# A decode step with paged attention: sample 0's scores two to a step, and sample 1's keys and values loaded apart

## The chip, the cores and the metric

One Trainium2 chip, one of its cores. The metric is the device time of one execution in microseconds (us), lower is better. A core has a matrix engine (PE, its weight loads shown as PEld), a vector engine (DVE), a scalar engine (ACT), GpSimd (POOL) and SyncE (SP). SP and POOL each issue data transfers (DMA) from a queue of their own, in program order; an instruction that waits for a semaphore holds up all that stands behind it on its engine.

## The reference, cut to what matters

Two decoder layers run on one prompt of 512 tokens and on 8 samples of 8 new tokens each. The second layer is sparse attention. For each sample it reads 32 pages of 128 tokens from a cache through a page table, for compressed blocks, for selected blocks and for a window:

```python
def fetch(idx):
    ...
    return get(pk, ks_new), get(pv, vs_new)
...
kw_all = jnp.concatenate([win_k.astype(kw.dtype), kw], axis=1)
vw_all = jnp.concatenate([win_v.astype(vw.dtype), vw], axis=1)
o = nsa_attend(q, pos, gates, kc, vc, c_end, overlap, fetch, kw_all, vw_all, kw_pos)
```

The kernel computes selected attention densely: it scores all 32 pages of a sample and adds a large negative number to the blocks that were not selected. All of it is float32. The prompt goes through the same layer with its own keys and values.

## The kernel before

The part that matters is the third stage, from the last prompt attention to the end. Every engine runs an order written out by hand (`pe_third`, `act_third`, `dve_third`, `sp_third`, `pool_third`), and semaphores tie them together.

**The prompt's steps.** Prompt attention has 8 units of 9 steps (`SU` = 9, `U` = 72): one compressed step and eight tiles. PE's loop over `i` issues the scores of step `i`, the transposes of step `i - 2` and the values of step `i - 3`, with the samples' compressed attention as filler (`pe_fill`). In unit 7, steps 63 to 71, it also issues sample 0's scores over selected keys, `pe_scores(pe, 0, x)`: one group of four pages to a step for the groups 0 to 6 (`INSIDE` = 7). Group 7, the window's keys and the new keys follow in the three loops 72 to 74 (`i >= U`). DVE takes the scores out of PSUM in the same places (`dve_scores`, L2378).

**The samples' loops.** After that, for each sample n, PE multiplies a tile of the prompt's output weights (`pe_out_tile`, L2441) and then goes through the ten parts of sample n: transposes of its probabilities (`pe_turn`, L2313), products with its values (`pe_values`, L2332), and between them the scores of sample n + 1 (`pe_scores`, L2292; the new keys are L2296). So the keys of sample 1 are wanted during sample 0's loop, and its values during its own.

**The loads.** A sample has 8 groups of 4 pages. Each page is 128 rows of 2 KB: 1 KB of keys and 1 KB of values. SP loads one half of each group and POOL the other. For sample 0 the keys come first (`load_keys`, L2233) and then the values (`load_values`, L2243), in transfers of 128 KB; the values of group i go into the place that held the keys of group i, so that load waits for `scored >= i + 1`. For samples 1 to 7 one transfer of 256 KB brings a page's keys and values together (`load_kv`, L2256). Before each pair of groups the engine reads four page numbers into registers (`page_ids`, L1714). Then come the window's keys on SP (L2261) and its values on POOL (L2265), 512 KB each, and SP's output weight tile of 512 KB (L2491). The order in SP is

```python
for pair in range(NG // 2):
    load_values(sp, 0, 0, pair)
for n in range(1, NB):
    for pair in range(NG // 2):
        load_kv(sp, 0, n, pair)
    load_window_keys(sp, n)
```

and POOL's is the same with `load_window_values`.

**The homes.** From sample 1 on, keys go round 8 homes and values round 16. `ring[0]` to `ring[11]` are twelve areas of 1,024 columns, which the prompt's attention uses until late: `ring[0:4]` its four probability buffers `Pb`, `ring[4]` and `ring[5]` the compressed probabilities `pc`, `ring[6]` with the start of `ring[7]` their transposes `pcT`, `ring[8:11]` the transposed probabilities `PTb`, `ring[11]` the masks. `vv0` and `vv1` hold the prompt's values; `page_homes` hold sample 0's keys and then its values. `wait_keys_home` and `wait_values_home` say what each first use waits for: `("t", i, h)` is the prompt's transposes of step i, `("pv", i)` its values of step i, `scored` and `valued` count the groups of the samples.

Of the kernel before, what the change touches and what calls it, by code (L numbers as in the profile page):

```python
# [260 lines left out]
def build(nc, v):  # L261

    with ExitStack() as ctx:
# [1364 lines left out]
        U = len(steps)  # L1628
# [507 lines left out]
        page_homes = halves(cring_slots)  # L2136
        z0, z1, c0, c1, s0, s1, s2, s3 = page_homes
        vv0, vv1 = halves([vv_[:, 0:SLOT]])
        k_homes = ring[0:4] + [vv0, vv1, c0, s0]
        v_homes = [ring[5], ring[6], ring[7], ring[9], LAST_KEYS, z0, z1, c1] + [ring[8], ring[10], ring[11], ring[4], s1, s2, HEAD_KEYS, s3]  # L2140
        first_k, first_v = page_homes + [ring[4]], page_homes + [HEAD_KEYS]
        PTr = ph_[:, 0:3 * TP].rearrange("p (s n) -> p s n", s=3)
        top[0] = mark_end
# [12 lines left out]
        for at in range(NB * NL):  # L2156
            n, i = at // NL, at % NL
            for h in range(2):
                v_count[h][values_sem(n, i)] += 32 if i < NG else 16 * h
                v_total[h, n, i] = v_count[h][values_sem(n, i)]  # L2160
                if n and i < NG:
                    continue
                k_count[h][keys_sem(n, i)] += 32 if i < NG else 16 * (1 - h)
                k_total[h, n, i] = k_count[h][keys_sem(n, i)]
# [17 lines left out]
        def wait_keys_home(eng, n, i):  # L2182

            at = (n - 1) * NL + i
            if n == 0 and i < NG:
                eng.wait_ge(pe_c, PC_["pool", NB - 1, NG // 2 + i // 2])
            elif n == 0:
                eng.wait_ge(pe_a, PE3["t", 3 * SU, 0])
            elif at < 4:
                eng.wait_ge(pe_a, PE3["t", tile_step[at - 4], 1])  # L2190
            elif at < 6:
                eng.wait_ge(pe_a, PE3["pv", U - 1])
            elif at < KR:
                eng.wait_ge(valued, page_homes.index(k_homes[at]) + 1)
            else:
                eng.wait_ge(scored, ((at - KR) // NL + 1) * NJ + (at - KR) % NL + 1)

        def wait_values_home(eng, n, i):

            at = (n - 1) * NL + i  # L2200
            if n == 0 and i < NG:
                eng.wait_ge(scored, i + 1)
            elif n == 0:
                eng.wait_ge(pe_a, PE3["s", 4 * SU - 1])
            elif at < 4:
                eng.wait_ge(pe_a, PE3["t", tile_step[at - 4], 1])
                if at == 2:
                    eng.wait_ge(dve_c, DC_["sel", NB - 1])
            elif at == 4 or 8 <= at < 11:
                eng.wait_ge(pe_a, PE3["pv", U - 1])  # L2210
                if at == 10:
                    eng.wait_ge(dve_a, DV3["m", U - 1, 1])
            elif at == 11:
                eng.wait_ge(scored, NG + 1)
            elif at == 14:
                eng.wait_ge(valued, NJ)
            elif at < KS:
                eng.wait_ge(valued, page_homes.index(v_homes[at]) + 1)
            else:
                n0, i0 = (at - KS) // NL + 1, (at - KS) % NL  # L2220
                eng.wait_ge(valued, n0 * NJ + JS.index(i0) + 1)
# [14 lines left out]
        def load_values(eng, half, n, pair):  # L2236
            ids = page_ids(eng, 0, ((n * (NG // 2) + pair) * 2 + half) * GP)
            for d in range(2):
                i = 2 * pair + d
                wait_values_home(eng, n, i)  # L2240
                for j in range(2):
                    lo = (2 * half + j) * KVW
                    eng.dma_start(values_home(n, i)[:, lo:lo + KVW], page_of(ids[2 * d + j])[:, KVW:2 * KVW])\  # L2243
                        .then_inc(v_in[half][values_sem(n, i)], 16)

        def load_kv(eng, half, n, pair):
            ids = page_ids(eng, 0, ((n * (NG // 2) + pair) * 2 + half) * GP)
            for d in range(2):
                i = 2 * pair + d
                wait_keys_home(eng, n, i)  # L2250
                wait_values_home(eng, n, i)
                for j in range(2):
                    lo = (2 * half + j) * KVW
                    k, vals = keys_home(n, i)[:, lo:lo + KVW], values_home(n, i)[:, lo:lo + KVW]
                    both = bass.AP(k.tensor, k.offset, [list(k.ap[0]), [vals.offset - k.offset, 2], [1, KVW]])
                    eng.dma_start(both, page_of(ids[2 * d + j]).rearrange("p (x c) -> p x c", x=2))\  # L2256
                        .then_inc(v_in[half][values_sem(n, i)], 16)
# [5 lines left out]
        def load_window_values(pool, n):  # L2263
            wait_values_home(pool, n, NG)
            pool.dma_start(values_home(n, NG), v["win_kv"][n, :, HALF:2 * HALF]).then_inc(v_in[1][values_sem(n, NG)], 16)  # L2265

        def scores_bank(n, i):
            return i % 2 if n == 0 and i < INSIDE else 2 + i % 2

        def pe_scores(pe, n, i):  # L2270

            if i < NG:
                for h in range(2):
                    if n:
                        pe.wait_ge(v_in[h][values_sem(n, i)], v_total[h, n, i])
                    else:
                        pe.wait_ge(k_in[h][keys_sem(n, i)], k_total[h, n, i])
            elif i == NG:
                pe.wait_ge(k_in[0][keys_sem(n, NG)], k_total[0, n, NG])
            if n == 0 and i == INSIDE:  # L2280
                pe.wait_ge(dve_a, DV3["m", U - 1, 1])
            if n * NJ + i >= 2:
                pe.wait_ge(kept, n * NJ + i - 1)
            bank = ps[:, scores_bank(n, i), :]
            if i <= NG:
                for gp in range(2):
                    if i < NG:
                        keys = keys_home(n, i).rearrange("p (q c) -> p q c", q=GP)[:, :, gp * P:gp * P + P]
                        out = bank[gp * DH:gp * DH + DH].rearrange("p (q n) -> p q n", q=GP)
                    else:  # L2290
                        keys, out = keys_home(n, NG)[:, gp * TP:gp * TP + TP], bank[gp * DH:gp * DH + DH]
                    last = pe.matmul(out, qblk[:, gp, n, gp * DH:gp * DH + DH], keys, start=True, stop=True)  # L2292
            else:
                for x in range(2):
                    for gp in range(2):
                        last = pe.matmul(bank[gp * DH:gp * DH + DH, x * NS:x * NS + NS], qblk[:, gp, n, gp * DH:gp * DH + DH],  # L2296
                                         knew[:, 2 * x + gp, :], start=True, stop=True)
            last.then_inc(scored, 1)
# [17 lines left out]
        def pe_values(pe, n, at):  # L2316
            j = JS[at]
            pe.wait_ge(copied, n * NJ + at + 1)
            if n == 0 and j < NG:
                for h in range(2):  # L2320
                    pe.wait_ge(v_in[h][values_sem(0, j)], v_total[h, 0, j])
            if j == NG:
                pe.wait_ge(v_in[1][values_sem(n, NG)], v_total[1, n, NG])
            if at == 0:
                pe.wait_ge(*((combined, n) if n else (dve_a, DV3["o", 7])))
            pt = PTr[:, at % 3, :]

            def add(x, m, at_row, values, start, stop):

                for g in range(G):  # L2330
                    rows, o = slice(32 * g, 32 * g + 32), at_row + 32 * g
                    last = pe.matmul(ps[rows, OB, x * DH:x * DH + DH], pt[0:m, o:o + 32], values[:, g * DH:g * DH + DH],  # L2332
                                     start=start, stop=stop)
                return last

            if j == NG + 1:
                add(0, NS, 0, vv[0:NS, 4, 0:KVW], False, True)
                last = add(1, NS, P, vv[0:NS, 4, KVW:2 * KVW], True, False)
            else:
                for q in range(4):  # L2340
                    values = values_home(n, j)[:, q * KVW:q * KVW + KVW]
                    last = add(0 if j < NG else 1, P, q * P, values, j == 0 and q == 0, j == NG and q == 3)
            last.then_inc(valued, 1)
# [129 lines left out]
        def sp_third(sp):  # L2473
# [11 lines left out]
                load_values(sp, 0, 0, pair)  # L2485
            for n in range(1, NB):
                for pair in range(NG // 2):
                    load_kv(sp, 0, n, pair)
                load_window_keys(sp, n)
                sp.wait_ge(tile_done, n)  # L2490
                sp.dma_start(rows_all, v["out_tiles"][n]).then_inc(tile_in, 16)  # L2491
# [12 lines left out]
        def pool_third(pool):  # L2504
# [9 lines left out]
                load_values(pool, 1, 0, pair)  # L2514
            for n in range(1, NB):
                for pair in range(NG // 2):
                    load_kv(pool, 1, n, pair)
                load_window_values(pool, n)
            pool.wait_ge(win_out, 32 * NB)

# [2 lines left out]
        def pe_third(pe):  # L2523
            pe_rows_turn(pe, 0, 1)
            prompt_cmp_scores(pe, 1)
            for i in range(U + 3):
# [11 lines left out]
                    pe_fill(pe, i // SU + 1, i % SU, "b")  # L2538
                if 3 <= i < U + 3 and not values_first(i):
                    prompt_values(pe, i - 3)  # L2540
                if 0 <= i - (U - SU) < INSIDE:
                    pe_scores(pe, 0, i - (U - SU))
                if i >= U:
                    pe_scores(pe, 0, INSIDE + i - U)
                if i < U:
# [69 lines left out]
        def dve_third(dve):  # L2615
# [7 lines left out]
            for i in range(U + 4):  # L2623
# [11 lines left out]
                    prompt_cmp_max(dve, 1)  # L2635
                if i == 6:
                    prompt_cmp_probs(dve, 1)
                if 0 <= i - (U - SU) < INSIDE:
                    dve_scores(dve, 0, i - (U - SU))
                if U <= i < U + NJ - INSIDE:  # L2640
                    dve_scores(dve, 0, INSIDE + i - U)
            for n in range(NB):
# [164 lines left out]
```

## Time and profile before

| | |
|---|---|
| median of 3 runs | 1221.73 us (1216.88 to 1222.3) |
| the profiled execution, its own time | 1219.12 us |
| its span, first to last instruction | 1217.5 us |
| busy in the span: PE, DVE, ACT, POOL | 1160.9, 487.7, 424.7, 206.2 us |
| mean granted clock of PE | 0.976 |
| DMA over the span | 238.76 MB, mean 196 GB/s |

Times inside the profile count from the span's first instruction. Busy time of PE is modelled from pipelined instructions, so it tells where PE was not waiting, and not that it ran at its best. A DMA share of 1.00 means that the packets in flight add up to 16 engines' time. An idle gap stands in brackets with what ended it.

### The profile page before, as it was taken

The numbers are of one execution on the slowest core, as the hardware profiler recorded it, in microseconds if no ns is written. First come the engines' busy times: TensorE is split into PE (matmuls) and PEld (weight loads), VectorE is DVE, ScalarE is ACT, GpSimd is POOL, SyncE is SP. The second block draws the span as 40 slices with busy tenths as digits, with TensorE's granted clock in tenths as the row PEclk, the third lists the DMA queues.
The fourth block names the chain that finished last, engine by engine and source line by source line (L and its number), as shares of the span: only waits on it lengthen the run. The fifth ranks groups of instructions, "written<-read, shape, count | busy, mean of one in ns | idle before, by whom it ended". The sixth has DMA issues, their size and how long they took to land.

```text
span 1217.5 us, 25231 instructions
## 1 busy us (share of the span) xinstructions
PE 1160.9 (95%) x9077; PEld 740.8 (61%) x9077; DVE 487.7 (40%) x1500; ACT 424.7 (35%) x1079; POOL 206.2 (17%) x347
## 2 busy tenths in 40 slices
PE   3899999999989999999999999999999979999995
PEld 1677774666767757567777656655555434445552
DVE  1544032345441430202300666656667623433345
ACT  3322113233221321010110465666666434444442
POOL 0000000000000011112211222222223344433400
PEclk8899999999999999999989999999999999999998
DMA  9654435303036112225035756776676499999972
GB/s 378 288 208 173 159 134 203 139 1 139 1 155 214 69 69 74 74 74 194 8 107 181 274 200 227 272 273 225 241 259 219 139 357 357 356 356 353 355 260 79
DMA packets 97015, 238.76 MB, mean 196 GB/s; under 512 B 12794, under 2 KB 50812, under 8 KB 92540
## 3 DMA queue, kind: packets, MB, share of 16 engines
q1 hardware_dynamic: 73468, 164.95, 38.0%
q0 software_dynamic: 23424, 72.21, 17.0%
q8 instruction: 72, 1.18, 0.4%
q14 instruction: 51, 0.42, 0.1%
HBM read 227.57 MB, written 17.05 MB: 201 GB/s over the span
## 4 chain that ended last, share of the span: by engine, by line
PE 88%; DMA 6%; DVE 3%; SPq 1%; issue 1%; ACT 1%; DVEq 1%; ACTq 0%
PE ps L412 28%; PE ps L423 7%; PE ps L1252 5%; PE ps L2292 5%; PE ps L1892 5%; PE ps L2441 4%; PE ps L1756 4%; DMA wring<-in_weights 3%; PE ps L1796 3%; PE ps L1779 3%; PE ps L2332 3%; PE ps L2313 3%; DMA wring<-in_win_kv 1%; PE ps L1577 1%; PE ps L1928 1%; PE ps L394 1%
## 5 line engine op out<-in xcount | busy, mean ns | idle before, releaser
L412 PE MATMUL ps<-arena,wring 128*128 128x288 f32 x1408 | 364.0, 416 | 2.2 <-DMA wring<-in_weights 2.2
L412 PEld LDWEIGHTS ps<-arena,wring 128*128 128x128 f32 x1408 | 267.4, 193 | 85.9 <-issue 14.2
L1736 POOL DMA_DIRECT2D arena<-in_cmp_pages x128 | 71.4, 558 | 237.7 <-PE ps L1899 135.7
L423 PE MATMUL ps<-wring,arena 128*128 128x512 f32 x192 | 90.1, 604 | 0.0
L1827 DVE CUSTOM_DVE_ANT_0 wring<-ps,wring 128x128 f32<-128x128 f32 (+3 forms) x128 | 57.6, 488 | 72.0 <-PE ps L1756 71.7
L2378 DVE CUSTOM_DVE_ANT_1 arena<-ps,small 128x512 f32<-128x512 f32 x64 | 44.3, 693 | 97.1 <-PE ps L2292 97.1
L1819 ACT ACTIVATE wring<-ps 128x128 f32<-128x128 f32 (+3 forms) x128 | 49.1, 435 | 84.2 <-PE ps L1779 84.1
L1805 ACT ACTIVATE wring<-wring,arena 128x128 f32<-128x128 f32 (+3 forms) x128 | 70.6, 559 | 4.0 <-DVE arena L1827 4.0
L2354 ACT ACTIVATE arena<-arena 128x512 f32<-128x512 f32 (+1 forms) x88 | 56.9, 648 | 40.6 <-DVE arena L2394 40.6
L2365 ACT ACTIVATE arena<-ps 128x512 f32<-128x512 f32 x72 | 43.0, 597 | 80.7 <-PE ps L2313 80.7
L1892 PE MATMUL ps<-arena 128*32 128x256 f32 x1024 | 68.2, 382 | 0.0
L1252 PE MATMUL ps<-arena,wring 128*128 128x288 f32 x256 | 65.4, 419 | 2.4 <-DMA wring<-in_weights 2.4
L1494 ACT ACTIVATE arena<-ps 128x288 f32<-128x288 f32 x20 | 8.2, 412 | 154.8 <-PE ps L412 154.8
L1252 PEld LDWEIGHTS ps<-arena,wring 128*128 128x128 f32 x256 | 50.1, 196 | 16.5 <-DMA wring<-in_weights 2.5
L2441 PE MATMUL ps<-arena 128*128 128x512 f32 x128 | 57.9, 601 | 1.9 <-DVE arena L1877 1.9
L2313 PEld LDWEIGHTS ps<-fixed,arena 128*128 128x128 f32 x288 | 30.9, 141 | 40.1 <-ACT arena L2354 22.0
L423 PEld LDWEIGHTS ps<-wring,arena 128*128 128x128 f32 x192 | 34.0, 191 | 29.9 <-issue 29.6
L1756 PE MATMUL ps<-arena 64*128 64x512 f32 (+3 forms) x256 | 51.8, 482 | 0.2 <-ACT arena L1581 0.2
L1537 DVE SCALAR_TENSOR_TENSOR arena<-arena 128x576 f32<-128x576 f32 x12 | 9.1, 760 | 105.1 <-DMA arena<-arena 105.1
L1779 PEld LDWEIGHTS ps<-fixed,wring 128*128 128x128 f32 x320 | 35.7, 143 | 24.9 <-issue 22.4
L2256 POOL DMA_DIRECT2D arena<-in_kv_pages x56 | 39.5, 710 | 55.8 <-PE ps L2332 37.0
L1779 PE MATMUL ps<-fixed,wring 128*128 128x128 f32 x320 | 48.2, 282 | 0.4 <-DVE wring L1839 0.4
(391 smaller groups left out, 1622.7 us busy)
## 6 DMA issues: line engine op xcount, KB each, us to landing
wring<-in_weights SPq DMA_DIRECT2D x27, 2048.0 KB, 10.5
arena<-in_cmp_pages SPq DMA_DIRECT2D x128, 256.0 KB, 4.8
arena<-in_cmp_pages POOLq DMA_DIRECT2D x128, 256.0 KB, 5.8
wring<-in_kv_pages SPq DMA_DIRECT2D x56, 256.0 KB, 7.7
wring<-in_kv_pages POOLq DMA_DIRECT2D x56, 256.0 KB, 7.0
arena<-in_kv_pages POOLq DMA_DIRECT2D x56, 256.0 KB, 7.1
arena<-in_kv_pages SPq DMA_DIRECT2D x56, 256.0 KB, 11.4
out_win_k_out<-in_win_kv SPq DMA_DIRECT2D x8, 512.0 KB, 12.1
```

What stands on the lines that cost most here:

```text
L412: last = pe.matmul(out[:, 0:HT], w[:, k, ct * P:ct * P + P], moving[k][:, half * HT:half * HT + HT], start=(k == 0), stop=(k == KT - 1))
L423: last = pe.matmul(main, tokens, w[:, k, :], start=(k == 0), stop=(k == KT - 1))
L1252: last = pe.matmul(ps[:, OUT_BANKS[j % 6], 0:HT], w[:, k, n % 4 * P:n % 4 * P + P], moving[k][:, half * HT:half * HT + HT], start=(k == 0) ...
L1736: eng.dma_start(cring[page_slot(q)][:, 2 * half + j, :], v["cmp_pages"][bass.ds(ids[2 * d + j], 1)] .rearrange("o p c -> (o p) c")).then_i ...
L1756: last = pe.matmul(ps[:, SB + g2, 0:(t + 1) * P], qT[rows, u, t * P:t * P + P], kk[2 * br + u // 4][rows, 0:(t + 1) * P], start=True, stop ...
L1779: last = pe.transpose(ps[:, TB + h, n * P:n * P + P], Pb[:, tile_no[i] % 4, h, n * P:n * P + P], ident)
L1805: act.activation(Pb[:, b, h, 0:s], Pb[:, b, h, 0:s], ACT.Exp, scale=-1.0, bias=negm[:, b, h:h + 1], accum_out=sums[:, b, h:h + 1]).then_in ...
L1827: dve.tensor_tensor_reduce(Pb[:, b, h, 0:(t + 1) * P], ps[:, SB + h, 0:(t + 1) * P], causal4[:, (3 - t) * P:TP], -1.0, 3.0e38, ALU.add, AL ...
L1892: last = pe.matmul(ps[32 * j:32 * j + 32, half, x * KVW:x * KVW + KVW], wpool[:, x, 32 * q:32 * q + 32], page[:, j, x * KVW:x * KVW + KVW] ...
L2292: last = pe.matmul(out, qblk[:, gp, n, gp * DH:gp * DH + DH], keys, start=True, stop=True)
L2313: last = pe.transpose(bank[:, q * P:q * P + P], SS[:, o + q * P:o + q * P + P], ident)
L2441: last = pe.matmul(ps[:, 0, :], tile_w[:, k, :], zT[:, k, 0:TP], start=(k == 0), stop=(k == KT - 1))
```

## The change

Sample 0's groups are scored two to a step: groups 0 and 1 in step 63, 2 and 3 in step 64, 4 and 5 in step 65, group 6 in step 66. Group 7 stays in loop 72. DVE's instructions move along.

For sample 1 alone, `load_apart` takes the place of `load_kv`. In place of four calls with 4 transfers of 256 KB, each queue has eight with 4 of 128 KB: the keys of groups 0 to 5, the values of groups 0 to 3, the keys of groups 6 and 7, the values of groups 4 to 7. Each call reads its page numbers anew. PE's scores of sample 1 wait for the keys alone, and its values' products wait for the values. Samples 2 to 7 load as before.

The homes are dealt out anew. The first two of the key homes are now `ring[5]`, which waits for the transposes of step 63, and `ring[6]`, which waits for the values of step 63; the next two are `ring[0]` and `ring[1]`. The value homes take the areas that are left, with their waits.

```diff
-        k_homes = ring[0:4] + [vv0, vv1, c0, s0]
-        v_homes = [ring[5], ring[6], ring[7], ring[9], LAST_KEYS, z0, z1, c1] + [ring[8], ring[10], ring[11], ring[4], s1, s2, HEAD_KEYS, s3]
+        k_homes = [ring[5], ring[6], ring[0], ring[1]] + [vv0, vv1, c0, s0]
+        v_homes = [ring[8], ring[7], ring[2], ring[3], LAST_KEYS, z0, z1, c1] + [ring[9], ring[10], ring[4], ring[11], s1, s2, HEAD_KEYS, s3]
...
-                if n and i < NG:
+                if n > 1 and i < NG:
                     continue
...
+            elif at == 0:
+                eng.wait_ge(pe_a, PE3["t", U - SU, 0])
+            elif at == 1:
+                eng.wait_ge(pe_a, PE3["pv", U - SU])
             elif at < 4:
-                eng.wait_ge(pe_a, PE3["t", tile_step[at - 4], 1])
+                eng.wait_ge(pe_a, PE3["t", tile_step[at - 6], 1])
...
-            elif at < 4:
-                eng.wait_ge(pe_a, PE3["t", tile_step[at - 4], 1])
-                if at == 2:
+            elif at == 10:
+                eng.wait_ge(scored, NG + 1)
+            elif at <= 4 or 8 <= at <= 11:
+                eng.wait_ge(pe_a, PE3["pv", U - 1])
+                if at == 1:
                     eng.wait_ge(dve_c, DC_["sel", NB - 1])
-            elif at == 4 or 8 <= at < 11:
-                eng.wait_ge(pe_a, PE3["pv", U - 1])
-                if at == 10:
+                if at == 11:
                     eng.wait_ge(dve_a, DV3["m", U - 1, 1])
-            elif at == 11:
-                eng.wait_ge(scored, NG + 1)
...
+        def load_apart(eng, half, part):
+
+            if part == 0:
+                for pair in range(3):
+                    load_keys(eng, half, 1, pair)
+            elif part == 1:
+                for pair in range(2):
+                    load_values(eng, half, 1, pair)
+            elif part == 2:
+                load_keys(eng, half, 1, 3)
+            else:
+                for pair in range(2, 4):
+                    load_values(eng, half, 1, pair)
...
+        def inside_of(i):
+            return [x for x in range(INSIDE) if U - SU + x // 2 == i]
...
-                    if n:
+                    if n > 1:
                         pe.wait_ge(v_in[h][values_sem(n, i)], v_total[h, n, i])
...
-            if n == 0 and j < NG:
+            if n <= 1 and j < NG:
                 for h in range(2):
-                    pe.wait_ge(v_in[h][values_sem(0, j)], v_total[h, 0, j])
+                    pe.wait_ge(v_in[h][values_sem(n, j)], v_total[h, n, j])
...
-                    load_kv(sp, 0, n, pair)
+                    if n == 1:
+                        load_apart(sp, 0, pair)
+                    else:
+                        load_kv(sp, 0, n, pair)
...
-                if 0 <= i - (U - SU) < INSIDE:
-                    pe_scores(pe, 0, i - (U - SU))
+                for x in inside_of(i):
+                    pe_scores(pe, 0, x)
...
-                if 0 <= i - (U - SU) < INSIDE:
-                    dve_scores(dve, 0, i - (U - SU))
+                for x in inside_of(i):
+                    dve_scores(dve, 0, x)
```

POOL's loads change as SP's do.

## Rows read from the trace of the kernel before

**Rows 1.** Windows: busy us (instructions) of each engine, PE clock, DMA share, GB/s.
```profile
912.00:931.00 19.00, 19.00 (x202) 12.30 (x196) 13.81 (x61) 12.17 (x38) 8.94 (x16) 1.00 0.91 290
...
945.00:964.00 19.00, 18.56 (x154) 10.69 (x152) 14.88 (x67) 10.35 (x36) 4.30 (x8) 1.00 0.37 112
964.00:1000.00 36.00, 27.45 (x386) 13.95 (x384) 9.33 (x27) 13.26 (x34) 19.98 (x29) 0.95 0.95 316
972.00:1006.00 34.00, 24.18 (x380) 12.06 (x382) 7.86 (x21) 12.60 (x32) 16.01 (x24) 0.90 1.05 357
1007.00:1175.00 168.00, 166.23 (x2421) 84.03 (x2420) 68.34 (x239) 75.63 (x192) 62.62 (x90) 1.00 1.05 357
```

**Rows 2.** The chain that ended last, sample 0's loop: start us, us, what.
```profile
973.04 10.18 DMA wring<-in_kv_pages
...
987.04 17.68 DMA wring<-in_win_kv
...
1006.70 7.06 PE ps L2441 x16
```

**Rows 3.** PE's waits, 966 to 1007: total us, times, longest.
```profile
PE ps L2292 <- DMA arena<-in_kv_pages: 4.5, 1, 4.5
PE ps L2292 <- DMA wring<-in_kv_pages: 4.1, 2, 2.3
```

**Rows 4.** Timeline of PE: start us, us, instruction, xcount, idle before it.
```profile
951.66 0.44 PE L1779 MATMUL ps<-fixed,wring 128*128 128x128 f32 x2 [0.44 <-DVE wring L1839]
...
977.03 1.08 PE L2292 MATMUL ps<-wring,arena 128*64 128x512 f32 x4
```

**Rows 5.** The chain again, later samples.
```profile
1016.93 1.01 PE ps L2292 x4
...
1033.33 1.01 PE ps L2292 x4
...
1034.57 7.07 PE ps L2441 x16
...
1172.80 1.01 PE ps L2292 x4
...
1174.04 7.07 PE ps L2441 x16
```

**Rows 6.** PE's waits, 1007 to 1174.
```profile
PE ps L2332 <- ACT arena L2365: 1.5, 6, 0.3
```

**Rows 7.** Window keys, the transfer at 1158.3: issue ns, start, us to landing.
```profile
L2261 SPq DMA_DIRECT2D arena<-in_win_kv x1: 591/591/591, 1158.3 to 1158.3; - x1
...
DMA to landing us min/median/max: 9.7/9.7/9.7
```

**Rows 8.** SP's waits, 931 to 970.
```profile
SPq L2243 <- PE ps L2292: 24.5, 8, 9.1
```

**Rows 9.** Timeline of POOL.
```profile
916.50 2.30 POOL L2233 DMA_DIRECT2D arena<-in_kv_pages  x4 [1.14 <-issue]
920.18 2.32 POOL L2233 DMA_DIRECT2D arena<-in_kv_pages  x4 [1.38 <-PE ps L1892]
...
964.97 1.13 POOL L2243 DMA_DIRECT2D arena<-in_kv_pages  x2 [8.95 <-PE ps L2292]
967.54 2.83 POOL L2256 DMA_DIRECT2D wring<-in_kv_pages  x4 [1.44 <-PE ps L1796]
```

**Rows 10.** Timeline of SP's issues.
```profile
912.35 12.68 SPq L2233 DMA_DIRECT2D arena<-in_kv_pages  x16
...
966.97 8.12 SPq L2256 DMA_DIRECT2D wring<-in_kv_pages  x8
```

**Rows 11.** Chain in full, SP's reads of page numbers.
```profile
965.40 0.30 SPq L1714
...
966.82 0.05 SPq L2256
```

**Rows 12.** All key transfers of sample 0: us to landing.
```profile
DMA to landing us min/median/max: 3.0/4.1/4.8
```

**Rows 13.** All window keys from SP: us to landing.
```profile
DMA to landing us min/median/max: 7.8/10.2/17.7
```

More of the change, by code:

```diff
@@ L2516, in pool_third @@
                 for pair in range(NG // 2):
-                    load_kv(pool, 1, n, pair)
+                    if n == 1:
+                        load_apart(pool, 1, pair)
+                    else:
+                        load_kv(pool, 1, n, pair)
                 load_window_values(pool, n)
```

## The prediction

> **What bounds the kernel now.** I read the windows first, then the chain of waits through the place of the change, then PE's own waits and the queues. The windows show two regimes [rows 1]. From 945 to 964 the DMA engines are mostly idle (share 0.37, 112 GB/s). From 972 to 1006 they are full (1.05, 357 GB/s) while PE is busy for only 24.2 of 34 us. From 1007 to 1175 both are full: PE 166.2 of 168 us, DMA again 1.05 and 357 GB/s.
>
> The chain says what PE waits for in the second regime: it runs through a load of sample 1's pages, 10.18 us from 973.04, and one of its window keys, 17.68 us from 987.04, until sample 1's weight tile begins at 1006.70 [rows 2]. PE's waits say the same: 4.5 + 4.1 = 8.6 us, all before scores and all for pages [rows 3]. Sample 1's first scores start at 977.03 [rows 4], so this pass takes 1006.70 - 977.03 = 29.7 us. The same pass one sample later goes from 1016.93 to 1034.57, 17.6 us [rows 5]. So 12.0 us could be had here. The 3.4 us that no named wait holds lie in idle time charged elsewhere and in a granted clock of 0.90 [rows 1].
>
> Whether they can be kept is read from the third regime. PE goes at (1174.04 - 1034.57) / 5 = 27.9 us a sample [rows 5] and waits for no transfer in it: only 1.5 us, for ACT [rows 6]. A sample brings 32 pages of 0.262 MB, 1.05 MB of window and a tile of 0.52 MB, 9.96 MB; at 357 GB/s that is 27.9 us too. The two are level, and PE merely runs behind by what the stalls at 977 to 1006 cost it. How far behind is seen at the end: sample 7's window keys, issued at 1158.3, land 9.7 us later at 1168.0 [rows 7], and PE scores them at 1172.80 [rows 5]. This is 4.8 us of slack. A PE that starts sample 1 earlier than that meets the loads.
>
> **The change part by part.** *Two scores to a step, and the early homes.* SP waited eight times for sample 0's scores before it could load values over the keys, 24.5 us in all, the longest 9.1 us [rows 8]; POOL's last such wait is 8.95 us and ends at 964.97 [rows 9]. That longest one is for group 7, which stays in loop 72. Seven waits get shorter and the last gets longer by as much, because sample 1's loads stand behind it in both queues. They left at 966.97 on SP [rows 10] and 967.54 on POOL [rows 9], and still do. By then `ring[5]` and `ring[6]` have long been free, and so have the homes that they replace: SP went from its page numbers straight into the load at 966.82 [rows 11]. I take 0 for both.
>
> The scores that move do the same PE and DVE work. In steps 67 to 69 they no longer stand between a tile's scores and the transposes that wait for DVE. PE waited 0.44 us there at 951.66 [rows 4] with one group of scores, about 1.0 us, in front of it. Without it the wait could be 1.0 us longer, or vanish, as DVE has one group less too: -0.4 to +1.0. I take +0.5, nearer to the long wait because DVE's chain to those transposes stays. Steps 63 to 65 get two groups each and PE is then the later engine. Whatever comes of it delays group 7, and so the loads, by as much.
>
> *Sample 1 in 128 KB transfers.* The bytes are the same, the transfers half as large and twice as many: 32 in place of 16 on each queue, with eight reads of page numbers in place of four. The trace has this form in sample 0's keys. SP issued sixteen in 12.68 us [rows 10] and needs 1.42 us for the next page numbers (965.40 to 966.82) [rows 11]: 14.1 us for four calls, 3.53 us each. POOL's calls start 920.18 - 916.50 = 3.68 us apart [rows 9]. A call brings 0.524 MB, so the queues give 149 + 142 = 291 GB/s. The window over those loads shows 290 GB/s [rows 1]. With 256 KB, SP issued eight in 8.12 us [rows 10] and POOL four in 2.83 us [rows 9], 258 and 371 GB/s: there the DMA engines were the limit, and now it is the issue.
>
> The Trainium skill has a sentence that would say otherwise. Its page "DMA: Bandwidth & Descriptors", section "Issuing engines are not separate DMA queues", calls the time that a sequencer spends on starting a DMA usually small relative to the DMA. The rows here do not agree, as four transfers of a queue move in 524/357 = 1.5 us and take 3.5 us to start; by that sentence the split would be free, and the sum would be that of the first rival.
>
> *When PE gets its keys.* Groups 0 to 5 are three calls: the last is issued by 967.54 + 3 x 3.68 = 978.6 and lands within 4.8 us [rows 12], at 983.4; group 5 is wanted near 988, so the waits of 4.1 us go. Groups 6 and 7 are the sixth call, on POOL from 967.54 + 5 x 3.68 = 985.9 to 988.2; at 4.1 us to landing (median, [rows 12]) group 7 is there at 992, when PE wants it. The wait of 4.5 us goes too. Their homes are free when sample 0's fifth group is through its values, about 984. What is late next is the window's keys. SP issues them after eight calls: 966.97 + 8 x 3.53 = 995.2, against 987.04 before. An undisturbed pass wants them 16.4 us after its first scores [rows 5], at 993.4. From issue to landing such a transfer took 7.8 to 17.7 us [rows 13]; 4.8 us, the longest of a 128 KB one [rows 12], is a floor. I take 7.8, as little is queued ahead of it: landed at 1003.0, and 1.24 us later, 1004.3, the tile of sample 1 can start; with the 0.5 us of the steps 1004.8, which is 1.9 us earlier than 1006.70. Bounds: 4.8 us give 4.9 earlier, 17.7 us give 8.0 later.
>
> *Where DMA stands then.* From 964 to 1000 it moved 316 x 36 = 11.4 MB [rows 1]. After the change: 0.5 MB of sample 0, 291 GB/s for 28.2 us is 8.2 MB, then 357 GB/s for 4.8 us is 1.7 MB; together 10.4 MB. It is 1.0 MB or 2.8 us behind. Bounds: 0 if the issue is no limit, and (357 - 291) x 28.2 us = 1.9 MB or 5.2 us if the old kernel lost nothing at the start. It never catches up, since it is full from then to the end. The slack of 4.8 us becomes 4.8 - 2.8 - 0.5 = 1.5 us.
>
> *Sum.* PE starts sample 1 1.9 us earlier and may keep 1.5 of it. The profiled execution took 1219.12 us, with its span of 1217.5: 1217.6 us after the change. The median of the runs lies 2.6 us above that execution, so the forecast is 1221.7 - 1.5 = 1220.2 us.
>
> **The rivals.** They are counted from the median. *The split is free.* If the queues keep DMA at 357 GB/s, sample 1's 8.4 MB and the windows' 1.05 MB are in 26.4 us after 969, at 995.5. PE would start its tile some 9 us earlier, the 4.8 us of slack end it there: 1216.9. For it: DMA's share was 0.91 already at 290 GB/s [rows 1], so it might be nearer to full than the rate says. Against: the two issue paces.
>
> *All waits go.* The window's keys come by 993.4 and later loads keep up: -12.0, 1209.7. For it: the waits of PE were for pages alone. Against: 32 transfers stand ahead of them, and 168 us at share 1.05 leave no room.
>
> *The loads start earlier.* If something in the order lets sample 1's keys out at 948 while DMA idles [rows 1], the six groups, 3.1 MB, are a head start of 8.8 us on DMA: 4.8 - 2.8 + 8.8 = 10.8 us may be kept, 1211. I read the code as excluding it.
>
> *Slower: the window's keys.* They are now SP's 33rd transfer after sample 0. If they take as long as the 17.7 us of the old sample 1 [rows 13], they land at 1012.9, and PE starts sample 1 8.0 us later than before: 1229.7. The change turns to a loss when they take over 9.7 us, and passes 0.5% at about 15.8 us. For it: the median of all is 10.2 us. Against: those stood behind a full queue.
>
> **How the numbers follow.** Forecast 0.60; free split 0.17; all waits 0.07; earlier start 0.05; late window keys 0.11. A measurement of this kernel tells about 0.5%, 6.1 us, from no change. Faster by more are the second and third rivals and a corner of the first: 0.14. Slower by more is most of the last, 0.07, and 0.02 for a price in the prompt's steps above my bound: 0.09. The rest, 0.77, is within 0.5%. The range goes from 1213 to 1227: it holds the forecast with its bounds, the free split and the milder half of the late keys, and leaves out the other two rivals and the worst of the last, 0.17.
>
> **What would show it.** Right: `load_apart` starts at about 967; its transfers come at 3.5 us a call and DMA is near 290 GB/s until 995; PE's waits for pages before 993 are gone and one for the window's keys, 7 to 10 us, stands in their place; sample 1's tile starts near 1004.8; and the slack at sample 7 is 2 us or less, or PE waits for transfers there. Wrong: a first load of sample 1 before 964, a window of 350 GB/s over sample 1's loads, or a period of the later samples other than 27.9 us. PE's clock is the other risk: where PE waited, the granted clock fell to 0.90 on average, and many small waits later could cost more than their sum.

## The result, and the profile after

The changed kernel is slower: 1227.13 us median of 17 runs (1223.66 to 1235.05), against 1220.11 us for 17 runs of the kernel before (1216.76 to 1225.54). The ratio is 1.0055, 95% interval 1.0039 to 1.0071. The forecast was 1220.2 us and no change, with a range that ends at 1227.0.

The profiled execution has a span of 1227.7 us, 10.2 more than before, and more than the medians differ. The windows of the changed kernel answer to [rows 1]; the last two are shorter ones.

```profile
945.00:964.00 19.00, 17.42 (x150) 10.73 (x150) 13.36 (x61) 11.38 (x40) 1.08 (x2) 1.00 0.11 35
964.00:1000.00 36.00, 29.25 (x424) 14.58 (x420) 10.02 (x29) 13.46 (x35) 20.35 (x38) 0.94 0.82 252
1007.00:1175.00 168.00, 160.33 (x2271) 81.23 (x2271) 63.51 (x225) 72.38 (x183) 64.51 (x93) 0.97 1.04 350
...
1000.00:1006.00 6.00, 0.77 (x2) 0.30 (x4) 0.00 (x0) 0.00 (x0) 4.10 (x6) 0.50 0.97 352
...
1054.00:1060.00 6.00, 6.00 (x120) 3.13 (x119) 1.40 (x4) 4.56 (x12) 3.05 (x5) 1.00 0.80 240
```

From 964 to 1000 DMA moved 252 x 36 = 9.1 MB where it had moved 11.4 [rows 1]. That is 2.3 MB, or 6.4 us at 357 GB/s, before sample 1's loop has begun. Later the engines are full again, except just after 1048.

PE's waits from 925 to 1190 in the changed kernel (total us, times, longest; L2311 are the scores, L2460 the tile, L1779 the prompt's transposes), beside [rows 3, 4, 6]:

```profile
PE ps L2311 <- DMA wring<-in_win_kv: 7.8, 1, 7.8
PE ps L2311 <- DMA arena<-in_kv_pages: 6.1, 2, 4.1
...
PE ps L1779 <- DVE wring L1839: 1.6, 1, 1.6
...
PE ps L2311 <- DMA wring<-in_kv_pages: 1.5, 1, 1.5
```

Its timeline says where they lie:

```profile
977.36 1.08 PE L2311 MATMUL ps<-wring,arena 128*64 128x512 f32 x4
...
992.25 1.79 PE L2311 MATMUL ps<-arena 128*64 128x512 f32 x4 [1.99 <-DMA arena<-in_kv_pages]
...
1005.23 1.97 PE L2311 MATMUL ps<-wring,arena 128*64 128x512 f32 x4 [7.83 <-DMA wring<-in_win_kv]
...
1007.90 7.94 PE L2460 MATMUL ps<-arena 128*128 128x512 f32 x16 [0.27 <-DMA arena<-in_out_tiles]
...
1036.08 1.25 PE L2311 MATMUL ps<-arena 128*64 128x512 f32 x4 [4.14 <-DMA arena<-in_kv_pages]
...
1040.43 1.98 PE L2311 MATMUL ps<-wring,arena 128*64 128x512 f32 x4 [1.46 <-DMA wring<-in_kv_pages]
...
1044.73 7.13 PE L2460 MATMUL ps<-arena 128*128 128x512 f32 x16
```

The pass over sample 0 is about as long as before, 1007.9 - 977.4 = 30.5 us against 29.7: the two waits of before at groups 2 and 3 (4.1 us) and the one at group 7 (4.5 us) are gone, and 2.0 us at group 6 and 7.8 us for the window's keys stand in their place. New are two waits in sample 1's pass, at 1036 and 1040, for groups 6 and 7 of sample 2. Before, that pass had none. It takes 1044.7 - 1007.9 = 36.8 us and not 27.9. The two waits are 5.6 us of these 8.9; beside them PE's granted clock is 0.70 from 1006 to 1012, 0.57 from 1036 to 1042 and 0.86 from 1042 to 1048, where it was 0.99 to 1.00 before.

After that nothing more is lost or won. The chain, with a load of sample 2's keys and values on SP, and the tiles of samples 2, 3 and 7, beside [rows 5]:

```profile
1022.99 17.39 DMA wring<-in_kv_pages
...
1040.43 1.98 PE ps L2311 x4
...
1044.81 7.06 PE ps L2460 x16
1072.69 7.06 PE ps L2460 x16
...
1184.20 7.06 PE ps L2460 x16
```

Sample 2's tile is 10.2 us later than before and so is sample 7's, 1184.20 against 1174.04. The whole difference of the two spans is made before 1045.

SP's issues in the changed kernel, beside [rows 10] (L2245 sample 0's and then sample 1's values, L2235 keys, L2277 the window's keys), and the window keys of sample 2, beside [rows 13]:

```profile
946.34 19.33 SPq L2245 DMA_DIRECT2D arena<-in_kv_pages  x4
967.23 6.71 SPq L2235 DMA_DIRECT2D wring<-in_kv_pages  x8
...
997.40 0.44 SPq L2277 DMA_DIRECT2D wring<-in_win_kv  x1
...
L2277 SPq DMA_DIRECT2D wring<-in_win_kv x1: 2057/2057/2057, 1024.0 to 1024.0; - x1
...
DMA to landing us min/median/max: 17.6/17.6/17.6
```

Group 7 of sample 0 holds both queues from 947 on, and sample 1's first load leaves at 967.23. Eight calls take 997.40 - 967.23 = 30.2 us. Sample 2's window keys land at 1024.0 + 17.6 = 1041.6. Before, they were issued at 1018.0 and took 7.8 us: 1025.8.

### The profile page after: what moved, and what is told of

Read it like the earlier page. It is cut to its first block, busy times and chain, and to the rows that moved or that the text cites. A ratio compares the mean times of both kernels' runs of the same rounds, so it can differ in the third digit from the quotient of the medians.

```text
span 1227.7 us, 25393 instructions
## 1 busy us (share of the span) xinstructions
PE 1163.3 (95%) x9077; PEld 741.3 (60%) x9077; DVE 487.2 (40%) x1500; ACT 424.7 (35%) x1079; POOL 212.1 (17%) x363
## 4 chain that ended last, share of the span: by engine, by line
PE 86%; DMA 5%; SPq 3%; DVE 3%; issue 1%; DVEq 1%; ACT 0%; ACTq 0%
PE ps L412 27%; PE ps L423 7%; PE ps L1252 5%; PE ps L1892 5%; PE ps L2311 5%; PE ps L1756 4%; PE ps L2460 4%; DMA wring<-in_weights 3%; PE ps L1796 3%; PE ps L1779 3%; PE ps L2351 3%; PE ps L2332 2%; DMA wring<-in_kv_pages 1%; SPq L2272 1%; PE ps L1577 1%
## 5 line engine op out<-in xcount | busy, mean ns | idle before, releaser
L2460 PE MATMUL ps<-arena 128*128 128x512 f32 x128 | 58.7, 607 | 2.1 <-DVE arena L1877 1.9
L2332 PEld LDWEIGHTS ps<-fixed,arena 128*128 128x128 f32 x288 | 31.4, 142 | 40.3 <-ACT arena L2373 24.4
L1779 PEld LDWEIGHTS ps<-fixed,wring 128*128 128x128 f32 x320 | 35.7, 143 | 26.1 <-issue 21.6
L1779 PE MATMUL ps<-fixed,wring 128*128 128x128 f32 x320 | 48.2, 282 | 1.6 <-DVE wring L1839 1.6
L2311 PE MATMUL ps<-arena 128*64 128x512 f32 x156 | 42.5, 629 | 6.1 <-DMA arena<-in_kv_pages 6.1
```

The source lines that it names most:

```text
L1779: last = pe.transpose(ps[:, TB + h, n * P:n * P + P], Pb[:, tile_no[i] % 4, h, n * P:n * P + P], ident)
L2460: last = pe.matmul(ps[:, 0, :], tile_w[:, k, :], zT[:, k, 0:TP], start=(k == 0), stop=(k == KT - 1))
```

## The experiments

Theory A: the 128 KB transfers of sample 1 put DMA into debt, and PE pays it in sample 1's loop. Its rivals were B, POOL's queue takes the bandwidth from SP's; C, the steps are the loss; D, the new homes; E, the late window keys. All ratios are against runs of the kernel before in the same batch. "GB/s" is DMA's mean over the same 70 us of each profile, 930 to 1000 in the kernel before. The traces are not in step, so the window is moved in each by the time of one group of PE's instructions in the prompt, ahead of every edit. Here it is before, in the changed kernel, in e8 and in e10:

```profile
895.95 1.00 PE ps L1892 x16
...
895.36 1.00 PE ps L1892 x16
...
891.83 1.00 PE ps L1892 x16
...
891.45 1.00 PE ps L1892 x16
```

The changed kernel runs 0.6 us early by this, e8 4.1 us and e10 4.5 us, and e1 and e2 2.0 and 1.7 us late; the other traces are within 0.8 us. Times in the text count from each trace's own start unless it says otherwise.

| kernel | GB/s | median us | ratio, 95% interval |
|---|---|---|---|
| before | 217 | 1220.11 | 1 |
| changed | 183 | 1227.13 | 1.0055 (1.0039 to 1.0071) |
| e1: steps alone | 213 | 1222.29 | 1.0015 (0.9996 to 1.0035) |
| e2: homes and loads apart | 191 | 1227.05 | 1.0049 (1.0026 to 1.0071) |
| e3: steps and homes | 193 | 1227.49 | 1.0056 (1.0034 to 1.0077) |
| e12: loads apart alone | 186 | 1226.03 | 1.0038 (1.0011 to 1.0065) |
| e4: changed, page numbers once | 205 | 1225.30 | 1.0031 (1.0005 to 1.0057) |
| e5: changed, window keys early | 189 | 1228.57 | 1.0076 (1.0053 to 1.0099) |
| e6: e4, first keys early | 213 | 1221.69 | 1.0018 (0.9998 to 1.0037) |
| e7: before, POOL paced | 204 | 1216.31 | 0.9971 (0.9953 to 0.9988) |
| e8: changed, POOL paced | 178 | 1223.13 | 1.0039 (1.0026 to 1.0052) |
| e9: e6, POOL paced | 213 | 1218.68 | 0.9986 (0.9966 to 1.0005) |
| e10: e9, one score to a step | 217 | 1214.52 | 0.9962 (0.9940 to 0.9984) |
| e11: e10, window and tile early | 219 | 1218.34 | 0.9977 (0.9956 to 0.9998) |

**The parts one by one.** e1 is the kernel before with

```diff
-                if 0 <= i - (U - SU) < INSIDE:
-                    pe_scores(pe, 0, i - (U - SU))
+                for x in inside_of(i):
+                    pe_scores(pe, 0, x)
```

and the same in DVE's order. Expected:

> The kernel before with sample 0's scores two to a step and nothing else. Theory A (the 128 KB transfers of sample 1 bring DMA into a debt that PE pays in sample 1's loop): the steps cost at most what PE waits longer at step 69, 1.1 us, and the end moves by 0 to +1.5 us. Rival C (the steps are the loss): most of the 7 us, +5 to +7 us.

It came to +0.15%, an interval that holds zero: not the 7 us of C.

e2 takes the steps back out of the changed kernel:

```diff
-            return [x for x in range(INSIDE) if U - SU + x // 2 == i]
+            return [x for x in range(INSIDE) if U - SU + x == i]
```

> The changed kernel with sample 0's scores one to a step again, so sample 1's loads apart and the new homes alone. Theory A: DMA again near 250 GB/s from 964 to 1000, PE waits some 5 us in sample 1's loop for SP's half of sample 2, and the end is +5 to +8 us against the kernel before. Rival C (the steps are the loss): 0 to +2 us.

It came to +0.49%, with DMA at 250 GB/s from 964 to 1000 and 5.0 us of waits for pages, as A has it. Over the same stretch of its later trace, 965.66 to 1001.66, DMA is at 265 GB/s, still far under the 316 of before.

e3 takes the loads apart back out:

```diff
-                    if n == 1:
-                        load_apart(sp, 0, pair)
-                    else:
-                        load_kv(sp, 0, n, pair)
+                    load_kv(sp, 0, n, pair)
```

and so on POOL, with the counts and waits that belong to it.

> The changed kernel with sample 1 loaded by load_kv in 256 KB transfers again, so the steps and the new homes alone. Theory A: DMA near 316 GB/s from 964 to 1000 as before, the waits for pages of before come back, and the end is -1 to +1.5 us against the kernel before. Rival D (the new homes are the loss, since value homes wait for the prompt's last values): +5 us or more.

This missed: +0.56%, as much as the whole change, and D's number. Its SP waits (931 to 1000) and issues say why (L2212 is the wait for a value home, L2272 `load_kv`):

```profile
SPq L2212 <- PE ps L1796: 4.1, 1, 4.1
...
972.08 7.45 SPq L2272 DMA_DIRECT2D wring<-in_kv_pages  x8
```

With keys and values in one transfer, the first load waits for both homes, and the first value home is now `ring[8]`, free after the prompt's last values. It leaves at 972.08 and not at 966.97. DMA moves 268 GB/s from 964 to 1000, a debt again, made in another way. So e3 fits A's mechanism, but shows that the new homes cost as much when keys and values come together, and I needed the split by itself:

> The kernel before with sample 1's loads apart in 128 KB transfers and nothing else: the old homes, the scores one to a step. Theory A (the split's issue pace makes the debt): DMA near 250 GB/s from 964 to 1000, +0.4 to +0.7% against before, as e2_apart_only with the new homes. Rival D (the new homes hold sample 1's loads up also when they go apart): -0.2 to +0.2%.

e12 is the kernel before with `load_apart` for sample 1 and its counts and waits, the old homes and one score to a step. It came to +0.38% with 259 GB/s from 964 to 1000, just under A's range, and an interval that leaves out zero but reaches into D's range. The split alone is a loss. With the loads apart the new homes cost nothing that can be told: e2 and e12 overlap.

**Does winning earlier help?** e5 moves one transfer in SP's queue:

```diff
                         load_kv(sp, 0, n, pair)
-                load_window_keys(sp, n)
+                    if n == 1 and pair == 2:
+                        load_window_keys(sp, n)
+                if n > 1:
+                    load_window_keys(sp, n)
```

> The changed kernel with one move in SP's queue: sample 1's window keys go out behind the keys of its groups 6 and 7, ahead of the values of its groups 4 to 7. Theory A (DMA's debt sets the end, and what PE wins earlier it gives back): the wait of 7.8 us for the window's keys is gone or under 2 us, sample 1's tile starts 5 to 8 us earlier than 1007.9, the waits in sample 1's loop grow by about as much, and the end stays within 1.5 us of the changed kernel's, +5 to +8 us against before. Rival E (the window's late keys are the loss): the end comes 5 to 8 us earlier than the changed kernel's, -1 to +2 us against before.

The window's keys landed at 995.1, 10 us earlier, and PE did not wait for them. E falls all the same: the end is no earlier than the changed kernel's (+0.76%, 9 us, somewhat over A's +5 to +8). Sample 1's tile started at 1004.4, only 3.5 us earlier where A said 5 to 8, because its weights stand behind the values in the same queue. PE's waits (925 to 1190; L2460 is the tile):

```profile
PE ps L2460 <- DMA arena<-in_out_tiles: 9.5, 3, 7.8
PE ps L2311 <- DMA arena<-in_kv_pages: 3.7, 4, 1.4
```

Sample 2's tile then began at 1040.9, so the pass over sample 1 took 36.5 us, as long as in the changed kernel. The longest wait before moved to the next transfer of the queue, and part of what was won was given back.

**Paying the debt.** e4 reads the page numbers of sample 1 once for a pair:

```diff
-            ids = page_ids(eng, 0, ((n * (NG // 2) + pair) * 2 + half) * GP)
+            ids = ids_of(eng, half, n, pair)
```

where `ids_of` keeps the registers of sample 1's first call for the second.

> The changed kernel in which each queue reads sample 1's page numbers once for a pair of groups and keeps them for the second call, so four of eight reads of some 1.4 us go. Theory A (the debt is made by the issue pace): the calls for the values take 2.1 to 2.4 us and not 3.5, DMA moves some 0.8 MB more from 964 to 1000 than in the changed kernel, the window's keys land 4 to 6 us earlier, PE's waits in sample 1's loop fall under 3 us, and the end is -2 to +2 us against the kernel before. Rival B (POOL's queue takes the bandwidth from SP's whatever the debt): SP's transfers of sample 2 still take 15 to 17 us, PE still waits 5 us or more in sample 1's loop, and the end stays +4 to +7 us.

DMA rose from 252 to 291 GB/s from 964 to 1000, 1.4 MB, and in sample 1's pass 0.4 us of waits for pages were left. The end missed A's range, +0.31% or some 4 us, and is at the edge of B's; but B's waits in sample 1's loop are not there. The window's keys landed no earlier (1005.3) and PE waited 10.3 us for them. The interval of e4 overlaps that of the changed kernel, so by itself it does not tell whether the bytes help.

e6 adds an order that uses DMA's idle stretch, here on SP, with the same on POOL:

```diff
-            for pair in range(NG // 2):
-                load_values(sp, 0, 0, pair)
+            for pair in range(NG // 2 - 1):
+                load_values(sp, 0, 0, pair)
+            load_values(sp, 0, 0, NG // 2 - 1, (0,))
+            for pair in range(2):
+                load_keys(sp, 0, 1, pair)
+            load_values(sp, 0, 0, NG // 2 - 1, (1,))
```

> The changed kernel with the page numbers of sample 1 read once, and in both queues sample 1's keys of groups 0 to 3 ahead of the load of sample 0's values of group 7, so that 2.1 MB can move while DMA is idle between 945 and 964. Theory A: some 2.1 MB move there, the bytes up to 1000 come within 0.5 MB of the kernel before, and the end is 4 to 7 us earlier than the changed kernel's, -3 to +2 us against before. Rival B (POOL takes the bandwidth from SP's half, whatever the debt): +3 us or more against before, with waits of 4 us or more in sample 1's loop.

As expected: from 945 to 964 DMA moved 147 GB/s where the changed kernel had 35, 2.1 MB more; from 930 to 1000 it is 213 against 217 GB/s, 0.3 MB under the kernel before; and the end is 0.37 points under the changed kernel's, 2.2 us over the kernel before, at the upper edge of A's range. Paying the debt takes away about two thirds of the loss.

**POOL's lead.** e7 and e8 make POOL's load of a group of samples 2 to 7 wait for SP's half of the group three earlier:

```diff
                 wait_values_home(eng, n, i)
+                if half and n > 1:
+                    n0, i0 = (n, i - 3) if i >= 3 else (n - 1, i + NG - 3)
+                    eng.wait_ge(v_in[0][values_sem(n0, i0)], v_total[0, n0, i0])
```

> The changed kernel with the same pacing of POOL for samples 2 to 7. Theory A in its plain form (only the bytes count): the end stays at +5 to +8 us against before. Theory B (POOL's lead makes SP's half late and PE waits for the later half): the waits in sample 1's loop fall from 5.6 us to under 2 us, SP's transfers of sample 2 land in 8 to 11 us and not in 15 to 17, and the end is 3 to 6 us earlier than the changed kernel's, +1 to +4 us against before.

The changed kernel, so paced, is at +0.39%, 0.16 points better, but the two intervals overlap, and +0.39% lies between the ranges of the two theories. Its waits for pages in sample 1's pass were 1.2 us and not 5.6. Window keys of sample 2 from its trace:

```profile
L2280 SPq DMA_DIRECT2D wring<-in_win_kv x1: 347/347/347, 1017.8 to 1017.8; - x1
...
DMA to landing us min/median/max: 14.8/14.8/14.8
```

They land at 1032.6. The three traces must be set side by side for this: e8's is 4.1 us early, and its loads start late in it, since PE's granted clock was 0.72 from 949 to 955, ahead of them. So I count from SP's first load of sample 1: 966.97 before, 967.23 in the changed kernel, 965.27 in e8. From there the keys land after 58.8 us before, after 74.4 us in the changed kernel and after 67.3 us here. That is 8.5 us later than before the change where the changed kernel's are 15.5 us later, so some 7 us of that were POOL's lead. The debt was 6.4. The single transfer still takes 14.8 us and not the 8 to 11 that I had expected.

> The kernel before, in which POOL's load of a group of samples 2 to 7 also waits until SP's half of the group three earlier has landed, so POOL can't run ahead of SP. Theory A: PE never waits for transfers there, so nothing moves, -1 to +1.5 us, while the latest half, SP's, lands earlier (the slack at sample 7's window keys grows from 4.8 to 7 us or more). Theory B says the same of this kernel. If the pacing itself costs bandwidth, DMA falls under 350 GB/s and the end is +3 us or more.

Both theories missed here: the kernel before, paced, is 0.29% faster. Its trace does not say why. It leaves the other's course before the pacing can act: PE waits 5.0 us for a page ahead of its scores at 986.85, and POOL's first paced load goes out at 994.26. Sample 1's window keys landed at 1000.2 and not at 1004.7, and its tile started 3.7 us earlier, but the later passes gave that back: sample 7's tile is at 1174.50 against 1174.04. The slack did not grow to 7 us either. Sample 7's window keys, issued at 1157.7, took 12.7 us, and PE scores them at 1173.19, which leaves 2.8 us where 4.8 were before. The profiled execution took 1219.75 us, 3.4 us over e7's median, and where most runs keep their gain is not shown.

**Both remedies.**

> The changed kernel with page numbers read once and sample 1's first keys ahead of sample 0's group 7 (as in e6_reorder), and with POOL paced by SP's half (as in e8_after_paced). If debt and lead are two separate causes, their remedies add: e6 won 0.37 points of the changed kernel's 0.55%, e8 0.16, so about 0.0 to -0.2% against before, with window keys of sample 2 landing before 1029 and waits in sample 1's loop under 1 us. If they are one and the same, it stays at e6's +0.2%.

e9 is at -0.14%, an interval that holds zero, 0.32 points under e6. The two edits add. But pacing also takes 0.29% off the kernel before, where PE had no such wait to lose, so this gain is no proof that POOL's lead was a part of the loss.

> As e9_reorder_paced, with sample 0's scores one to a step as before the change. The steps bought nothing for DMA, since sample 1's keys can leave behind sample 0's group 6 at about 955 as well, and they cost PE 1.1 us at step 69: 0.5 to 1.5 us earlier than e9. If the steps were needed to have DMA's idle time filled, it is 1 us or more later than e9.

e10 takes the two scores to a step out of e9 with e2's edit. It has the lowest time, -0.38% (interval -0.60 to -0.16), and it beats both kernels. Its interval overlaps that of e7, which has pacing alone, so no run shows that the split and the new order add anything to the pacing. It is 4 us under e9, more than expected, but the two intervals overlap; what is plain is that the steps are not needed. Its trace is 4.5 us early ahead of the edited part, so its span of 1211.6 us is no measure.

> As e10_one_step_paced, with sample 1's window keys and weight tile ahead of the values of its groups 4 to 7 in SP's queue. PE's wait of 5 to 8 us for the window's keys goes, sample 1's tile starts near 996. With the slack of paced queues (near 7 us at the latest half) part of it can be kept: -0.3 to -0.7% against before. If only DMA's bytes decide, it gives the gain back in the loops of samples 1 to 3 and ends within 0.1% of e10.

e11 moves the window's keys and the tile of sample 1 ahead of the values of groups 4 to 7 in SP's queue. Sample 1's tile started at 995.3 and sample 2's at 1030.7: 35.4 us between them where 27.9 is the undisturbed time. It is no better than e10 (-0.23%), short of the -0.3 to -0.7% of the first half of its expectation. The gain was given back in sample 1's pass, as the second half had it, though the end is 0.15 points and not 0.1 from e10's. That bytes alone decide is not shown: e7 has moved fewer than the kernel before by 1000 (204 against 217 GB/s) and is faster.

## Why the prediction was wrong

*The bound and its two regimes* were right. What PE won at its keys was given back one sample later, and e5 and e11 show the same.

*The steps and the early homes*: right in the main. The first load left at 967.23 (forecast 967). PE waited 1.6 us at the transposes of step 67 in loop 69 (0.4 before), 1.2 us longer and a little over the bound of 1.0. e1 prices it at +0.15%, around zero.

*PE's keys*: right in kind. The waits at groups 2, 3 and 7 went; 2.0 us at group 6, where there had been none, were not foreseen. One wait for the window's keys came. It was 7.8 us, in the forecast range of 7 to 10, and the transfer took the 7.8 us that I chose. SP's calls took 30.2 us and not 28.2, so it was issued at 997.4, and sample 1's tile started at 1007.9 where I said 1004.8. PE was 1.2 us late and not 1.9 early.

*DMA's place* was mis-sized. I wrote 10.4 MB from 964 to 1000, a debt of 1.0 MB or 2.8 us with a bound of 5.2; it was 9.1 MB, 2.3 MB or 6.4 us, beyond the bound. The pace of 291 GB/s was too high by 3 to 11% (262 and 283 GB/s in the windows from 976 to 994), I let it run from the first issue on, and I let the engines be full again from 995 on, when 994 to 1000 shows 284.

*The slack* is the step that failed. The size of the debt alone does not explain the loss: with 6.4 in place of 2.8 the same sum gives 4.8 - 6.4 - 0.5 = -2.1 us, and the profile lost 10.2. "The slack of 4.8 us becomes 4.8 - 2.8 - 0.5 = 1.5 us" treats the two queues as one. PE needs the later half of a group, which is SP's: the chain runs through SP's load of 17.39 us from 1022.99. The old kernel held POOL back while PE stalled; POOL's waits for value homes from 985 to 1045, before (L2256 <- L2332) and after (L2272 <- L2351):

```profile
POOL wring L2256 <- PE ps L2332: 15.0, 2, 8.4
POOL arena L2256 <- PE ps L2332: 13.4, 3, 7.2
```

```profile
POOL wring L2272 <- PE ps L2351: 4.8, 1, 4.8
...
POOL arena L2272 <- PE ps L2351: 1.4, 1, 1.4
...
POOL wring L2272 <- issue: 10.0, 3, 7.6
```

28.4 us before, 6.2 us after. A wait of 7.6 us for which the profile names no releaser ends at 1018.9 in the changed kernel, in the place of one of 6.7 us before; with it the 6.2 are 13.8. What this does to the queues shows at 1011. By then POOL had issued 14 of its 16 transfers of sample 2 in both kernels, and SP 12 of 16 before but 8 after. SP and POOL in the changed kernel, from 985 to 1011:

```profile
L2272 SPq DMA_DIRECT2D wring<-in_kv_pages x6: 543/566/680, 1000.9 to 1006.6; - x6
L2272 SPq DMA_DIRECT2D arena<-in_kv_pages x2: 2892/3302/3713, 1007.4 to 1010.5; - x2
...
L2272 POOL DMA_DIRECT2D arena<-in_kv_pages x8: 708/712/721, 1003.7 to 1010.6; - x8
L2272 POOL DMA_DIRECT2D wring<-in_kv_pages x6: 708/712/716, 998.5 to 1003.0; - x6
```

With fewer waits POOL had caught up, and the whole delay lay on SP: its keys of sample 2 came 15.8 us later where the bytes account for 6.4. PE wanted the window's at 1033.3 + 1.2 = 1034.5 and they landed at 1041.6. The slack was gone at the first sample that it was asked of; I had looked for its end at the seventh. e8, where POOL may not lead by more than three groups, brings the window's keys from 15.5 to 8.5 us late, counted from the first load of sample 1, and takes the waits down to 1.2. So the traces show the lead at work there; how much of the end it cost is not shown, since e8's end is not clear of the changed kernel's.

The Trainium skill, page "DMA: Bandwidth & Descriptors", section "Queues, rings and completion order", says that each DMA engine takes turns between the queues that have work, packet by packet. It would fit that SP's window keys of sample 2 took 17.6 us while POOL's transfers beside them took 6.1 to 8.3; the turns themselves no run here shows.

*Why it was not paid back*: while PE stood still no homes came free. POOL waited 8.9 us for PE's products with values until 1054.5, and DMA's share fell to 0.80 and 240 GB/s in the window from 1054 to 1060, where before it had 356. I had written that DMA "is full from then to the end", and left this out.

*The rivals*: the one for the slow side was the window keys of sample 1 landing 17.7 us after their issue. They took 7.8. Those of sample 2 took 17.6. The free split is refuted by e12, which is 0.38% slower for the split alone. The range missed the median by 0.1 us. A kernel slower by over 0.5% had the chance 0.09, and for another reason than the one that came.

What stays open is the size in single runs: the profiled loss of 10 us against the medians' 7, and why pacing makes even the kernel before faster.

## What to carry to other kernels

Where transfers and matrix work are level, a stall is also what lets the loads get ahead: before removing it, count the bytes that the new order has moved by the time the old one had it behind, and take an order that fills an idle stretch of DMA first. When two queues bring the two halves of one operand, slack is that of the later half, and pacing the queue that leads is worth a trial: here it gained 0.29% on the kernel before, for a reason not shown, where issuing the window's keys earlier (e5) gained nothing. Splitting transfers costs issue time of the queue, and it showed here, where four transfers took 3.5 us to start and 1.5 us to move.

## What the runs showed of the hardware that I had not expected

The granted clock of PE falls within one such wait: 0.50 in the window from 1000 to 1006, the lower of the two levels (1.2 of 2.4 GHz), after PE had gone idle at 997.4. The next work pays for it. The window's scores took 1.97 us against 1.08 for the same instructions at full clock, and the tile of sample 1 took 7.94 us against 7.13 for sample 2's.

Two queues that load the same amount can be far apart in time: SP's transfer at 1024.0 landed after 17.6 us, while POOL's twelve from 1018 to 1034 landed in 6.1 to 8.3. A limit on POOL, which takes no byte away, made the kernel before 0.29% faster (interval 0.12 to 0.47).
